# A sample stage that reads a key and value cache: three load pieces with their own buffer, the first asked for earlier, and the next stage's norm moved

## What was changed

The cache buffer is placed behind the first rows rather than over them. A sequence's cache is loaded and cast in three pieces of 5, 4 and 4 tiles. The first sequence's load is issued ahead of the stores of the new rows; the wait for those stores ahead of the loop is gone. The next stage's norm is left to the sequence loop: the squares on ScalarE in sequences 0 to 3, the sum on TensorE in sequence 4, the root in sequence 4 and the scaling on VectorE in sequences 6 to 9 (`AHEAD_SUM, AHEAD_ROOT = 4, 5`). The border of the stage before moves on VectorE to a place between the attention units and the loop. GpSimd no longer waits for that border, nor shifts the last block's keys.

```diff
@@ -386,22 +386,18 @@
     for kind, T in (("P", 512), ("S", 128)):
         nt = T // 128
-        A.pos = free if kind == "P" else mark + 4096
+        A.pos = free
         N.od[kind] = B = Bufs()
-        if kind == "S":
-            at = A.pos
-            B.cst = A.buf("od_S_cst", [128, 13, 512])
-            end, A.pos = A.pos, free
-        B.kvs = [A.buf("od_%s_kvs%d" % (kind, i), [128, 512]) for i in range(2)]
+        first_rows = A if kind == "P" else Arena(nc, tables, keys)
+        B.kvs = [first_rows.buf("od_%s_kvs%d" % (kind, i), [128, 512]) for i in range(2)]
         for n, s, dt in (("gv", [128, nt, 256], F32), ("st6", [128, 6], F32), ("mv", [128, nt, 2], F32), ("rs_", [128, nt], F32),
                          ("vnb", [128, nt, 256], BF16), ("tmpm", [128, 256], F32)):
-            B.__setattr__(n, A.buf("od_%s_%s" % (kind, n), s, dt))
+            B.__setattr__(n, first_rows.buf("od_%s_%s" % (kind, n), s, dt))
         if kind == "S":
-            A.pos = end
-            B.vc, B.kTc = [A.buf("od_S_vc0", [128, 13, 256], BF16)], A.buf("od_S_kTc", [128, 26, 128], BF16)
+            B.cst = A.buf("od_S_cst", [128, 13, 512])
             K = Arena(nc, keys, mark)
-            B.vc.append(K.buf("od_S_vc1", [128, 13, 256], BF16))
-            B.kc, B.identb = K.buf("od_S_kc", [128, 13, 256], BF16), K.buf("od_S_identb", [128, 128], BF16)
+            B.vc = [K.buf("od_S_vc%d" % i, [128, 13, 256], BF16) for i in range(2)]
+            B.kc, B.kTc, B.identb = K.buf("od_S_kc", [128, 13, 256], BF16), K.buf("od_S_kTc", [128, 26, 128], BF16), K.buf("od_S_identb", [128, 128], BF16)
             B.ptsum, B.kTn, B.vnew = A.buf("od_S_ptsum", [128, 32]), A.buf("od_S_kTn", [128, 6, 128], BF16), A.buf("od_S_vnew", [128, 3, 256], BF16)
         for n, s, dt in (("qT", [128, 6, T], BF16), ("catO", [128, 4, T], BF16), ("uT", [128, 2, T], F32), ("rd", [128, 2, T], F32)):
             B.__setattr__(n, A.buf("od_%s_%s" % (kind, n), s, dt))
@@ -2067,6 +2063,10 @@
     for n in ("O6", "O0", "O1", "O2", "O4"):
         sp_load_w(N, sp, WNUM[place, n])
     if kind == "S":
+        sp.wait_ge(N["pe_odd"], ("y", "P", 3, "odd", 1, 7))
+        for n in range(2):
+            sp.wait_ge(N["st_kv%d" % n], last_staged("P", 3, n))
+        sp_cache(N, sp, 0)
         sp.wait_ge(N["dve_odd"], ("vn", kind, g, 0))
         sp.e.dma_start(out=dr["s_sgu_v"], in_=B.gv[:, 0, :]).then_inc(*N["st_vn"].up(0, 16))
     for n, tl in enumerate(kv_tiles(kind, g)):
@@ -2082,24 +2082,27 @@
             for b in range(16):
                 sp.e.dma_start(out=pv[b, W - 8:W, :], in_=st[8 * b:8 * b + 8, :]).then_inc(*sig.up(i if b == 15 else (i, b), 16))
     if kind == "S":
-        sp.wait_ge(N["st_vn"], 0)
-        sp.wait_ge(N["dve_odd"], ("gmlp", kind, g, 0))
-        sp.wait_ge(N["act_odd"], ("v", kind, g, 2))
-        for n in range(2):
-            sp.wait_ge(N["st_kv%d" % n], last_staged(kind, g, n))
-        for b in range(16):
-
-            if b:
-                sp.wait_ge(N["pool_odd"], ("vca", b - 1))
-            sp.e.dma_start(out=B.cst[:, 0, :], in_=dr["c128"][b]).then_inc(*N["ld_ca"].up((b, 0), 16))
-            sp.e.dma_start(out=B.cst[:, 1:5, :], in_=dr["c512"][b].rearrange("(a p) c -> p a c", p=128)).then_inc(*N["ld_ca"].up((b, 1), 16))
-            if b:
-                sp.wait_ge(N["pool_odd"], ("vcb", b - 1))
-            cv = dr["c2048"]
-            src = bass.AP(cv.tensor, cv.offset + b * 2048 * 512, [[16 * 512, 128], [512, 8], [1, 512]])
-            sp.e.dma_start(out=B.cst[:, 5:13, :], in_=src).then_inc(*N["ld_cb"].up(b, 16))
+        for b in range(1, 16):
+            sp_cache(N, sp, b)
     for n in ("OO0", "OO1"):
         sp_load_w(N, sp, WNUM[place, n])
+
+
+CACHE_PARTS = (("a", 0, 5), ("b", 5, 4), ("c", 9, 4))
+
+
+def sp_cache(N, sp, b):
+    B, dr = N.od["S"], N.dram
+    if b:
+        sp.wait_ge(N["pool_odd"], ("vca", b - 1))
+    sp.e.dma_start(out=B.cst[:, 0, :], in_=dr["c128"][b]).then_inc(*N["ld_ca"].up((b, 0), 16))
+    sp.e.dma_start(out=B.cst[:, 1:5, :], in_=dr["c512"][b].rearrange("(a p) c -> p a c", p=128)).then_inc(*N["ld_ca"].up(b, 16))
+    for n, (part, t0, nt) in enumerate(CACHE_PARTS[1:]):
+        if b:
+            sp.wait_ge(N["pool_odd"], ("vc" + part, b - 1))
+        cv = dr["c2048"]
+        src = bass.AP(cv.tensor, cv.offset + b * 2048 * 512 + 4 * n * 512, [[16 * 512, 128], [512, 4], [1, 512]])
+        sp.e.dma_start(out=B.cst[:, t0:t0 + nt, :], in_=src).then_inc(*N["ld_c" + part].up(b, 16))
 def pool_odd(N, pool, kind, g):
@@ -2108,29 +2111,26 @@
     if kind == "P":
         last = [i for i, p in enumerate(att_pairs(kind, g)) if p[0] == 0][-1]
         pool.wait_ge(N["pe_odd"], ("pv", kind, g, last))
-        for hp in range(2):
-            pool.e.tensor_copy(out=N.kT0[:, hp, 0:128], in_=N.kT0[:, hp, 512:640])
-        pool.e.tensor_copy(out=N.v0[:, 0, :], in_=N.v0[:, 4, :]).then_inc(*up(("shift", g)))
+        if g < 3:
+            for hp in range(2):
+                pool.e.tensor_copy(out=N.kT0[:, hp, 0:128], in_=N.kT0[:, hp, 512:640])
+            pool.e.tensor_copy(out=N.v0[:, 0, :], in_=N.v0[:, 4, :]).then_inc(*up(("shift", g)))
         if g >= 2:
             for i in range(last + 1, len(att_pairs(kind, g))):
                 pool.wait_ge(N["pe_odd"], ("pv", kind, g, i))
                 pool_copy(N, pool, 1)
     else:
-        wait_border(N, pool, place)
+        pool.wait_ge(N["pe_odd"], ("pv", "P", 3, len(att_pairs("P", 3)) - 1))
         pool.e.tensor_copy(out=B.identb[:], in_=N.ident[:]).then_inc(*up("identb"))
         for b in range(16):
-            pool.wait_ge(N["ld_ca"], (b, 1))
-            if b:
-                pool.wait_ge(N["pe_odd"], ("ct", b - 1, 8))
-            pool.e.tensor_copy(out=B.kc[:, 0:5, :], in_=B.cst[:, 0:5, 0:256]).then_inc(*up(("kca", b)))
-            if b >= 2:
-                pool.wait_ge(N["pe_odd"], ("cpv", b - 2))
-            pool.e.tensor_copy(out=B.vc[b % 2][:, 0:5, :], in_=B.cst[:, 0:5, 256:512]).then_inc(*up(("vca", b)))
-            pool.wait_ge(N["ld_cb"], b)
-            if b:
-                pool.wait_ge(N["pe_odd"], ("ct", b - 1, 22))
-            pool.e.tensor_copy(out=B.kc[:, 5:13, :], in_=B.cst[:, 5:13, 0:256]).then_inc(*up(("kcb", b)))
-            pool.e.tensor_copy(out=B.vc[b % 2][:, 5:13, :], in_=B.cst[:, 5:13, 256:512]).then_inc(*up(("vcb", b)))
+            for part, t0, nt in CACHE_PARTS:
+                pool.wait_ge(N["ld_c" + part], b)
+                if b:
+                    pool.wait_ge(N["pe_odd"], ("ct", b - 1, LAST_CT[part]))
+                pool.e.tensor_copy(out=B.kc[:, t0:t0 + nt, :], in_=B.cst[:, t0:t0 + nt, 0:256]).then_inc(*up(("kc" + part, b)))
+                if b >= 2:
+                    pool.wait_ge(N["pe_odd"], ("cpv", b - 2))
+                pool.e.tensor_copy(out=B.vc[b % 2][:, t0:t0 + nt, :], in_=B.cst[:, t0:t0 + nt, 256:512]).then_inc(*up(("vc" + part, b)))
     pool_cast(N, pool, CAST_UPTO.get(place, 0))
@@ -2187,8 +2187,6 @@
         N.wfree[ik] = N.wfree[iv] = pe_kv_tiles(N, pe, kind, g, place, tiles)
         if c0 == 0:
             pe_mix(N, pe, kind, g)
-    if not isP:
-        pe_ahead(N, pe, place)
     held = N.hold(4 if isP else 1)
     accs = []
     for j, bank in enumerate(held):
@@ -2266,6 +2264,7 @@
 CT = ((0, 4), (4, 4), (8, 2), (10, 4), (14, 4), (18, 4), (22, 4))
+LAST_CT = {"a": 8, "b": 14, "c": 22}
 def half_bank(ps):
@@ -2287,7 +2286,7 @@
 def pe_cache_values(N, pe, accs, b):
     B, pt = N.od["S"], N.od["S"].pT[(3 + b) % 2]
     ptv = pt[:].rearrange("p h q -> p (h q)")[:, 0:416].rearrange("p (h q) -> p h q", h=4)
-    pe.wait_ge(N["pool_odd"], ("vcb", b))
+    pe.wait_ge(N["pool_odd"], ("vcc", b))
     pe.wait_ge(N["dve_odd"], ("ptsum", b))
     for h in range(4):
         num, den = acc_parts(accs, h)
@@ -2310,7 +2309,9 @@
         if b:
             pe_cache_values(N, pe, accs, b - 1)
         pe.wait_ge(N["pool_odd"], ("kcb", b))
-        pe_cache_turn(N, pe, b, CT[3:])
+        pe_cache_turn(N, pe, b, CT[3:5])
+        pe.wait_ge(N["pool_odd"], ("kcc", b))
+        pe_cache_turn(N, pe, b, CT[5:])
         pss = []
         for par in range(2):
             ps, freed = N.claim(("cqk", par, b))
@@ -2325,6 +2326,8 @@
                 mm = pe.e.matmul(pss[h % 2][:, hp * 104 + 8 * tl:hp * 104 + 8 * tl + 8], lhsT=kt[po:po + 64, tl * 2 + hp, :],
                                  rhs=B.qT[po:po + 64, gg * 2 + hp, 8 * b:8 * b + 8], start=True, stop=True, skip_group_check=True)
         mm.then_inc(*up(("cqk", b)))
+        if b == AHEAD_SUM:
+            pe_ahead(N, pe, ("S", 0, "odd", 1))
     pe_cache_values(N, pe, accs, 15)
@@ -2384,9 +2387,6 @@
                 for t in range(nt):
                     act.wait_ge(N["dve_odd"], ("vn", kind, g, t))
                     act.e.copy(out=B.vnb[:, t, :], in_=B.gv[:, t, :]).then_inc(*up(("vnb", kind, g, t)))
-    if not isP:
-        act_ahead(N, act, place)
-        act_ahead_root(N, act, place)
     units = att_units(kind, g)
```

(13 more changed lines are left out.)

## What the kernel has to compute

```python
def odd_mixer(h, kv_bufs, w_in, rel_bias, sgu_ln_g, sgu_ln_b, sgu_w, sgu_b, w_out):
    z = h @ w_in
    qkv, du, dv = jnp.split(z, (C_QKV, C_QKV + D_WIDTH), axis=-1)
    ...
    for g, (window, dilation) in enumerate(((128, 1), (512, 4), (2048, 16))):
        kv_full = jnp.concatenate([kv_bufs[g], kv[:, :, :, g]], axis=1)
        # query i attends to keys at distances 0, d, 2d, ..., window, plus a bias for each head
        o_g, lse_g = dilated_attn(q[:, :, g], kv_full, offset, window, dilation, bias)
        new_bufs.append(kv_full[:, -window:])
    oc = sum over g of softmax_g(lse_g) * o_g
    vn = layernorm(gelu(dv), sgu_ln_g, sgu_ln_b)
    od = gelu(du) * (tril(sgu_w) @ vn + sgu_b)
    y = jnp.concatenate([oc, od], axis=-1) @ w_out
    return y, new_bufs, vn
# around it: x = x + rmsnorm(y); then h = rmsnorm(x) enters the next sub-layer
```

## The kernel as it stood

| | before |
|---|---|
| device time, three runs | 2822.39, 2984.0, 2756.61 us |
| median | 2822.39 us |
| profiled execution | 2753.68 us, span 2752.1 us |
| busy PE / PEld | 2077.8 us (75%) / 1104.0 us (40%) |
| busy VectorE / ScalarE / GpSimd | 1608.0 (58%) / 1361.1 (49%) / 501.1 us (18%) |
| mean granted TensorE clock, 8 cores | 0.840 to 0.845 |
| chain that ended last, cache loads `od_S_cst<-c` | 5% of the span |

### Its profile

How to read it: one execution, slowest core, us unless ns; L and a number is a source line. 1 busy time by engine, 2 the same in 40 slices (tenths; PEclk the granted TensorE clock), 3 DMA queues, 4 the chain that set the end, 5 groups by cost and what they waited for, 6 DMA issues and landing times.

```text
span 2752.1 us, 41838 instructions; the slowest of 8 cores (2726.8 to 2752.1 us)
## 1 busy us (share of the span) xinstructions
PE 2077.8 (75%) x12969; PEld 1104.0 (40%) x12969; DVE 1608.0 (58%) x2809; ACT 1361.1 (49%) x2713; POOL 501.1 (18%) x888
## 2 busy tenths in 40 slices
PE   3858739999788998985944299978686255599985
PEld 2323304444444444342413044445454154544444
DVE  1674926685446957465864875956535221285954
ACT  2454526675345767345443285745344121175843
POOL 3000001222000312010000031321101054431322
PEclk9968859999888999997967599999897555599997
DMA  9999863799952556483564156656768676656776
GB/s 151 174 142 148 133 76 123 164 201 194 169 118 87 189 171 218 150 197 77 138 116 141 58 198 207 223 189 245 150 173 165 176 283 249 246 201 204 235 206 217
DMA packets 134387, 474.76 MB, mean 173 GB/s; under 512 B 15795, under 2 KB 77533, under 8 KB 102787
## 3 DMA queue, kind: packets, MB, share of 16 engines
q1 hardware_dynamic: 68123, 314.74, 36.1%
q0 software_dynamic: 63024, 151.83, 31.6%
q10 hardware_dynamic: 3024, 5.51, 0.7%
HBM read 501.31 MB, written 156.33 MB: 239 GB/s over the span
## 4 chain that ended last, share of the span: by engine, by line
PE 41%; DVE 18%; DMA 17%; issue 11%; SPq 5%; ACT 4%; POOL 2%; another core or an unknown queue 1%; DVEq 1%; ACTq 0%; POOLq 0%
PE ps L1139 15%; PE ps L1797 10%; DVE ffn_P_c0t L1943 5%; DMA od_S_cst<-c 5%; DMA wslot<-wsc 4%; PE ps L1157 4%; PE ps L1404 2%; DVE ffn_P_act L1952 2%; DMA tile<-xp 2%; DVE yT_P L1094 2%; DMA wsc<-w_in_even 2%; PE ps L1003 1%; PE ps L1297 1%; PE ps L2148 1%; DMA y_p<-tile 1%
## 5 line engine op out<-in xcount | busy, mean ns | idle before, releaser
L1139 PE MATMUL ps<-hT,wslot 128*128 128x512 bf16 (+1 forms) x4760 | 916.6, 355 | 98.4 <-DMA wslot<-wsc 42.0
L1139 PEld LDWEIGHTS ps<-hT,wslot 128*128 128x128 bf16 x4760 | 441.4, 101 | 561.2 <-issue 125.9
L1906 ACT ACTIVATE ffn_P_c0t<-ps,ffnp 128x512 f32<-128x512 f32 x352 | 278.4, 791 | 89.3 <-DVE ffn_P_act L1952 89.3
L1797 PE MATMUL ps<-ffn_P_act,wslot 128*128 128x512 bf16 x1408 | 315.6, 380 | 0.2
L1946 DVE SCALAR_TENSOR_TENSOR ffn_P_c0t<-ffn_P_up,ffnp,ffn_P_c0t 128x512 f32<-128x512 f32 x352 | 264.4, 751 | 37.7 <-DVE ffn_P_c0t L1943 1.4
L1943 DVE SCALAR_TENSOR_TENSOR ffn_P_c0t<-ffn_P_up,ffnp,ffn_P_c0t 128x512 f32<-128x512 f32 x352 | 262.3, 745 | 6.0 <-ACT ffn_P_c0t L1906 5.1
L1094 DVE TENSOR_TENSOR yT_P<-yT_P,rstd_post 128x512 f32<-128x512 f32 x128 | 86.4, 686 | 304.5 <-ACT rstd_post L1044 304.5
L1582 DVE SCALAR_TENSOR_TENSOR ev_P_cc<-ev_P_ub,cbp,ev_P_cc 128x512 f32<-128x512 f32 x360 | 246.4, 743 | 0.5
L1903 ACT COPY ffn_P_up<-ps 128x512 f32<-128x512 f32 x352 | 207.1, 588 | 8.7 <-PE ps L1139 8.6
L1797 PEld LDWEIGHTS ps<-ffn_P_act,wslot 128*128 128x128 bf16 x1408 | 137.7, 98 | 167.0 <-issue 4.9
L1754 POOL COPY ffn_P_up<-hal 128x4 f32<-128x4 f32 x176 | 88.2, 501 | 519.2 <-ACT sq L1171 361.0
(11 more groups left out here) (339 smaller groups left out, 2932.7 us busy)
## 6 DMA issues: line engine op xcount, KB each, us to landing
wslot<-wsc SPq DMA_DIRECT2D x205, 1024.0 KB, 7.7
s_kv<-c POOLq DMA_DIRECT2D x128, 510.0 KB, 9.4
od_S_cst<-c SPq DMA_DIRECT2D x16, 2048.0 KB, 8.7
wsc<-w_up POOLq DMA_DIRECT2D x20, 1024.0 KB, 126.5
od_S_cst<-c SPq DMA_DIRECT2D x16, 1024.0 KB, 9.6
s_kv<-c POOLq DMA_DIRECT2D x32, 504.0 KB, 9.5
wslot<-wsc SPq DMA_DIRECT2D x20, 768.0 KB, 9.0
wslot<-wsc SPq DMA_DIRECT2D x25, 512.0 KB, 5.8
```

The costliest lines, as they stand in the source:

```text
L1139: mm = pe.e.matmul(ps[0:M, 0:T], lhsT=w[:, k, col0:col0 + M], rhs=N.hT[:, k, 0:T], start=(k == 0), stop=(k == 7))
L1797: mm = pe.e.matmul(N.down[o][:, 0:T], lhsT=w[:, j - k0, oc * 128:(oc + 1) * 128], rhs=B.act[:, j, :], start=(j == 0), stop=(j == 21))
L1906: act.e.activation(out=cd, in_=psv, func=AF.Identity, bias=N.ffnp[:, ch, prow + 3:prow + 4], scale=N.ffnp[:, ch, prow + 2:prow + 3]).then_inc(
```

## Forecast, written ahead of the run

The prediction took the odd stage's load-cast-load ring as the bound, with bytes and TensorE's ring as next limits. Sequences 36 us, plus early load 12, minus border 4, gave 44 us off about 2754: 2710 us, range 2680 to 2748.

## On the chip

New time over old: 0.9841, so faster.

| | before | after |
|---|---|---|
| device time, all runs | 2822.39, 2984.0, 2756.61, 2755.39 us | 2713.16, 2754.27, 2715.28, 2823.51 us |
| median | 2789.5 us | 2734.78 us |
| profiled execution | 2753.68 us, span 2752.1 us | 2713.16 us, span 2711.6 us |
| ratio | | 0.9841, 95% interval 0.9812 to 0.9869 |
| busy PE / VectorE / GpSimd | 2077.8 / 1608.0 / 501.1 us | 2080.6 / 1615.8 / 510.3 us |

The ratio compares only executions in which neither half of the chip ran at a lower granted clock, while the medians hold the others too; the experiment with fewer values met only executions with cores 4 to 7 at a lower clock, so it has no ratio and is read from cores 0 to 3. The ratio is 1.6% off 2755 us, which is 44 us. No engine lost work: the gain is waiting time.

The account below looks back on a forecast made before the run.

Parts of the forecast that it names:

- a ring: Odd stage's sequence loop: large piece loads (8.9 us), GpSimd casts, then it is asked for again; 12.9 us each.
- Two limits: Sequence loop after the change: 9.8 us for moving bytes, near 10 us for TensorE's chain; 10.5 us taken.
- TensorE's ring: Sequence loop: scores, exp, values, transposes and evictions, estimated near 10 us a sequence at the low granted clock of 0.50.
- 15 x 2.4 = 36 us: Sequence loop: saving claimed for fifteen sequences with three cache pieces, at 10.5 us a sequence.
- 347 GB/s: Cache loads: rate at full DMA share, 298/0.86, giving 9.8 us for a sequence's 3.41 MB.
- the allowance on top: Sequence loop: 10.5 us taken over limits of 9.8 and near 10 us, for their closeness and the norm's work.
- the early first load: Before the loop: first cache load issued near 2165 instead of 2193, hiding about one sequence, some 12 us saved.
- 4 us net: Ahead of the loop: cost charged for VectorE's border now just ahead of the cache, after the moved norm returns 5 us.
- The sum of 44 us: Whole kernel: total gain claimed, 36 + 12 - 4 = 44 us, from about 2754 us.
- The other side: Shared memory keeps sequences near 12.5 us; border, stores and norm outweigh early start: about 2765 us; over 2% slower, chance 0.05.

Follow-up runs that it names:

- the experiment with fewer values: Changed kernel with full loads, but weighted values of a cached sequence take 2 of 13 tiles; 2755.41 us median beside 2792.49 for the kernel before, no ratio.
- fewer bytes: Changed kernel loading 7 of 13 cache tiles from the second sequence on, all other work kept; 2695.87 us median, ratio 0.9817 to the kernel before.

## Afterwards

### Why the prediction was right

The forecast was 2710 us from about 2754, a gain of 44 us; the ratio of 0.9841 gives 0.0159 x 2755 = 44 us. Below, "the stage" is the stretch that changed, from SyncE's first issue after the weights to the reciprocal behind the sequence loop, in the mean of eight cores: 242.8 us before, 198.8 us after.

- **What bound the stage.** The forecast named a ring in which the large piece loads, GpSimd casts keys and values, and only then is the piece asked for again. That holds, and breaking this ring with a third piece is the main cause of the outcome: with the cache loaded in two pieces and all else of the change kept, the kernel gave back 32 us of the 44 (ratio 0.9958 against 0.9841; 33.9 us of stage time), at the old 12.8 us a sequence and a DMA share of 0.72.
- **What a sequence would take.** Two limits were set side by side: 9.8 us for the bytes at a full share, and about 10 us for TensorE's ring; 10.5 us was taken for both together, which made 15 x 2.4 = 36 us. Measured: 10.5 us after and 12.8 before on the slowest cores (10.6 and 13.0 in the mean of eight), which is 34 to 36 us. The limits could be parted. With 6 of 13 tiles not loaded a sequence took 9.6 to 10.0 us and the load left the chain of waits. With 44 of a sequence's 52 value matmuls left out and all bytes loaded it stayed at 10.6 us. So the loads bind, at 3.41 MB / 10.5 us = 325 GB/s. The forecast's 347 GB/s was scaled from one core's window, 298 GB/s at a share of 0.86, while the other seven cores had shares of 0.66 to 0.77; the other window that it cites, 269 at 0.72, scales to 374. 3.41 / 0.347 was some 0.7 us too low, and the allowance on top covered it. That allowance was an estimate for two close limits, so that it met 10.5 us so well is partly luck.
- **The rate.** All eight cores moved 319 to 328 GB/s at a DMA share of 0.93 to 0.98, which scales to 334 to 348 at a full share; in the loop before, they moved 244 to 270 GB/s at 0.66 to 0.74, which scales to 363 to 373. So the rate per busy engine was lower after the change. Two causes stand and were not parted: the cores load more at once, and the pieces of 4 tiles read runs of 8 KB where the piece of 8 tiles read 16 KB. With the large window cut to single tiles, so to runs of 2 KB, a core moved 196 GB/s at a share of 0.59, which scales to 332 GB/s although it asked for far less. The Trainium skill's "HBM Reference", section "Specifications (TRN2)", puts the memory's share at about 358 GB/s for each core of a pair when both stream. The measured 319 to 328 GB/s lie some 10% below that. Whether memory or the 16 DMA engines set the rate was not tried.
- **The first sequence.** The forecast gave 12 us to the early first load, as about one sequence hidden. All of the change but the third piece is worth 10.1 us of stage time together (232.7 us with two pieces against 242.8 before; 12 us by the ratio). A sequence is hidden: from SyncE's first issue to the key cast of the last piece it took 36.8 us before for the first sequence, and 40.2 us after for the second, in the mean of eight cores. But the cause was mis-assigned in part. With the first load asked for only after the stores the kernel lost 4.3 us of stage time (10 us by the ratios, with overlapping intervals), so the early place alone does not carry the 12 us. The dropped wait for the stores to land is a likely part of the rest: before, SyncE came to the loop 24.6 us after its first issue, and with the load late but without that wait 22.3 us. No run brought the wait back alone, and some 3 us of the rest stay open. The early load also delays the stores: on core 2 a copy waited 13.49 us for a store, 4.57 us before and 4.58 us with the load late.
- **Norm and border.** Moving the next stage's norm into the loop and the border of the stage before to the loop's start was charged with 4 us net; they cost nothing. With both put back where they were the kernel came to 0.9834 against 0.9841, and the stage to 198.7 against 198.8 us. The border ended at 2198.9, just ahead of the data at 2199.6, so it filled a wait. The sum of 44 us was met because the errors cancel: 36 against 33.9 us, 12 against 10.1 us, and 4 us charged that were not spent.
- **The other side.** The forecast's way to a slower kernel, a sequence that stays near 12.5 us because the cores already share what memory gives, did not come: the share had room, from 0.72 to 0.94 and more.

### What to carry to other kernels

When a loader waits for the consumer of its only buffer, read the DMA share beside the chain: here it stood at 0.72 with load and cast in strict turns, and rose to about 0.95. Cutting the buffer into pieces that come free one by one got it here with a buffer of the same size. Before going further, work out both floors: the bytes over the rate that all cores reach together (325 GB/s here, 10.5 us), and the ring of the compute engines (9.6 to 10.0 us). Here they lie within 1 us of each other, so removing one gains little. A load asked for early in the same queue as stores moves their landing too (a copy waited 13.49 us where it had waited 4.57), so count both.

### What the runs showed that was not expected

VectorE's multiply of the exponentials with the table (`od_S_pT`, 128x416, bf16 out, both inputs in SBUF) takes 591 ns at its shortest and up to 1657 ns in the kernel before; its median over the 16 sequences of the slowest core is 593 ns before, 880 ns after, and 1164 ns with fewer bytes loaded. It goes with GpSimd's casts of the cache: over the eight cores, 97 of 128 multiplies met no cast before, 15 of 128 after, and 12 of 128 with fewer bytes, and every one of these 124 took 0.59 us, while those that overlapped a cast by 0.3 us or more took 0.59 to 1.69 us. Two places of the kernel with fewer bytes, first beside a cast, then in the last sequence, after the casts:

```profile
2215.57 1.37 DVE L2534 TENSOR_TENSOR od_S_pT<-od_S_esb,tabc 128x416 bf16<-128x416 f32 x1 [2.95 <-ACT od_S_esb L2424]
...
2215.46 1.04 POOL L2131 CAST od_S_kc<-od_S_cst 128x1024 bf16<-128x1024 f32 x1
2216.45 1.40 POOL L2134 CAST od_S_vc<-od_S_cst 128x1024 bf16<-128x1024 f32 x1
...
2345.93 0.59 DVE L2534 TENSOR_TENSOR od_S_pT<-od_S_esb,tabc 128x416 bf16<-128x416 f32 x1 [2.95 <-ACT od_S_esb L2424]
```

The multiply and the value cast each grew, by 0.8 and 0.4 us against 0.59 and 1.04 us. The Trainium skill's "GPSIMD Engine Reference", section "1. Specifications", says that GpSimd's SBUF interfaces are shared with VectorE, with contention from VectorE instructions that have two SBUF inputs; the trace agrees, 0.59 us alone and 1.37 us beside a cast. In the changed kernel the loads bind; with fewer bytes to load the multiply stands on the chain (1.16 us at 2265.62). No run took the casts off GpSimd, so that cause is read from the coincidence in the traces and not tried.

TensorE's granted clock stayed at 0.50 to 0.59 in the loop's windows after the change (0.59 from 2225 to 2250 us), so at the lower of its two levels, 1.2 GHz and 2.4 GHz, for most of the time, as before (0.50), although TensorE's busy share rose from 0.59 (29.50 of 50 us) to 0.69 (34.39 of 50 us). The denser loop did not bring the higher clock, so it did not speed up TensorE's own ring.
